# The forget gate's product of a two-layer float32 model moved out of the split weight stream

### What does this kernel compute?

```python
def even_mixer(h, w_in, b_f, g_v, w_s, b_s, g_qn, g_kn, w_out):   # h = rms_norm(x, g)
    z = h @ w_in                                  # 1024 x (1024 + 1536 + 8)
    uv = jax.nn.gelu(z[..., :2 * A_WIDTH])
    u, v = uv[..., :A_WIDTH], uv[..., A_WIDTH:]
    ...                                           # q, k, vv: 512 columns each
    f_logit = z[..., o + 3 * FOX_WIDTH:].astype(jnp.float32) + b_f.astype(jnp.float32)
    log_f = jax.nn.log_sigmoid(f_logit)
    y_a = chunk_gmlp(u, v, g_v, w_s, b_s)         # v normed, mixed over time inside blocks of 128
    y_b = forgetting_attention(q, k, vv, log_f).astype(h.dtype)
    return jnp.concatenate([y_a, y_b], axis=-1) @ w_out
```

### Which lines change?

The gate's eight weight columns are loaded by a DMA of their own, issued by ScalarE ahead of its other small loads, into a free part of `row_small`, and VectorE multiplies them by the norm's gain. Behind the first wide block TensorE multiplies them with `x` itself in native float32: eight products of 128 x 8 by 128 x 512, four on each of two rounds, and the four of a round on four column groups, whose sums lie on partitions 0, 32, 64 and 96 of one bank. VectorE adds the four partial sums. The gate's block, its load, its split and its two accumulator banks leave the stream.

```diff
@@ TensorE
+        def forget_gate():
+            operand()
+            bank = open_aux("gate")
+            for first in (0, 4):
+                for g in range(4):
+                    last = nc.tensor.matmul(bank[32 * g:32 * g + HEADS, :], w_gate[:, first + g, :], x[:, first + g, :],
+                                            start=first == 0, stop=first == 4)
+            last.then_inc(aux_ready, 1)
+
         wide_block(a_hi, a_lo, inside=even_sums, wait_from=0)
+        forget_gate()
         wide_block(a_hi, a_lo, between=even_roots)
         pe.wait_ge(in_even, 16 * 4)
         transposes("w_sp", [w_sp[:, g, :] for g in range(4)])
         token_blocks(a_hi, a_lo, TT, name="g")
-        wh, wl = block_in(KT, 8, whole=True)
-        bank = open_acc("f")
-        open_acc("f spare")
-        for k in range(KT):
-            last = exact(bank[0:8, :], wh[:, k, :], wl[:, k, :], a_hi[:, k, :], a_lo[:, k, :], k == 0, k == KT - 1)
-        last.then_inc(acc_ready, 2)
-        block_done(2)
         token_blocks(a_hi, a_lo, TT, name="q", inside=gmlps)
@@ VectorE
+        dve.wait_ge(in_gate, 16)
+        for_pe(V.tensor_tensor(w_gate, w_gate, small[:, 80:80 + KT].rearrange("p (k one) -> p k one", one=1)
+                               .to_broadcast([P, KT, HEADS]), ALU.mult))
         free_aux(V.tensor_copy(sums, take_aux()[:, 0:8]), again=True)
...
+        partial = take_aux()
+        step(V.tensor_copy(gate[:, :], partial[0:HEADS, :]))
+        for r in (32, 64, 96):
+            (free_aux if r == 96 else step)(V.tensor_tensor(gate[:, :], partial[r:r + HEADS, :], gate[:, :], ALU.add))
         free_aux(V.tensor_copy(rstd[:, :], take_aux()), again=True)
...
-        take_acc()
-        f_bank = acc[:, (n_acc[0] - 1) % 4, :]
-        take_acc()
-        ins = V.tensor_tensor(gate[:, :], f_bank[0:8, :], rstd[0:8, :], ALU.mult)
-        ins.then_inc(acc_free, 2)
...
+        step(V.tensor_tensor(gate[:, :], gate[:, :], rstd[0:8, :], ALU.mult))
@@ ScalarE
+        act.dma_start(w_gate, ins["e_w_in_2"][0].rearrange("(k p) c -> p k c", p=P)[:, :, 2560:2560 + HEADS]).then_inc(in_gate, 16)
...
             ins_.then_inc(g_scaled, 1)
-        split_next()
         given()
-        evac.next(2)
@@ SyncE
         token(w, 512)
-        wide(w, 2560, 8)
```

More of the change, by code:

```diff
@@ L324, in build @@
     row_small = put("row_small", [P, P])
+    w_gate = row_small[:, 64:128].rearrange("p (k h) -> p k h", k=KT)
     masks = at("masks", [P, 3 * P], F32R, offset=sq_at)
@@ L425, in build @@
     in_half = [sem(f"in_half{h}") for h in range(2)]
-    in_even, in_pool = sem("in_even"), sem("in_pool")
+    in_even, in_pool, in_gate = sem("in_even"), sem("in_pool"), sem("in_gate")
     in_x_again = sem("in_x_again")
@@ L434, in build @@
     assert DOWN[-1][1] == FT
-    FOX_BLOCK = 18 + FT + 12 + 11 + 2
+    FOX_BLOCK = 18 + FT + 12 + 10 + 2
     CROSS_BLOCKS = [FOX_BLOCK + 2, FOX_BLOCK + 2 + 8 + FT + 12 + 8 + 4]
@@ L1492, in _ @@
         dve.wait_ge(acc_free, acc_read.value())
-        take_acc()
-        f_bank = acc[:, (n_acc[0] - 1) % 4, :]
-        take_acc()
-        ins = V.tensor_tensor(gate[:, :], f_bank[0:8, :], rstd[0:8, :], ALU.mult)
-        ins.then_inc(acc_free, 2)
-        acc_read.next(2)
-        newest[0] = acc_read
-        settle()
+        step(V.tensor_tensor(gate[:, :], gate[:, :], rstd[0:8, :], ALU.mult))
         for_act(V.tensor_scalar(gate[:, :], gate[:, :], small[0:8, 0:1], None, ALU.add))
```

### What did one profiled run look like?

The page is one execution under the profiler, slowest core; times in us unless marked ns, Lnnn a source line. Parts: engine busy times, 40 slices in busy tenths (PEclk is TensorE's granted clock), DMA queues, the critical chain, the costliest instruction groups (busy, mean ns, idle before and its releaser), DMA issues.

```text
span 1932.9 us, 22931 instructions
## 1 busy us (share of the span) xinstructions
PE 1892.2 (98%) x8727; PEld 1550.2 (80%) x8727; DVE 955.1 (49%) x1252; ACT 694.7 (36%) x1019; POOL 925.5 (48%) x415
## 2 busy tenths in 40 slices
PE   7999899999999999999999999999999999999999
PEld 5777788888888878678788888888888878888887
DVE  6877965444421348555564444212955474444201
ACT  4555433223232345444542323222234642223221
POOL 3474654544445444545444444444445544544442
PEclk9999999999999999999999999999999999999999
DMA  4231123232323322114223323233233223232322
GB/s 156 88 104 66 66 66 107 89 107 89 95 90 101 114 69 87 45 66 130 67 87 97 98 88 105 81 100 111 87 117 122 67 87 109 87 108 87 98 85 78
DMA packets 165176, 178.93 MB, mean 93 GB/s; under 512 B 4696, under 2 KB 152656, under 8 KB 164849
## 3 DMA queue, kind: packets, MB, share of 16 engines
q1 hardware_dynamic: 162092, 172.10, 27.9%
q10 hardware_dynamic: 3013, 5.84, 0.9%
HBM read 175.83 MB, written 2.10 MB: 92 GB/s over the span
## 4 chain that ended last, share of the span: by engine, by line
PE 58%; issue 22%; POOL 11%; DVE 6%; ACT 2%; SPq 1%; POOLq 0%; DMA 0%; DVEq 0%; ACTq 0%
PE acc L520 18%; PE acc L522 18%; PE acc L521 18%; POOL w_lo L2311 10%; PE aux L597 1%; POOL prob_e L2399 1%; DVE prod L1338 1%; PE aux L655 0%; PE acc L881 0%; SPq L449 0%; PE aux L520 0%; PE aux L521 0%; PE aux L522 0%; DVE a_lo L1152 0%; POOL xp L2388 0%
## 5 line engine op out<-in xcount | busy, mean ns | idle before, releaser
L2311 POOL TENSOR_TENSOR w_lo<-w_raw,w_hi 128x1024 fp32r<-128x1024 f32 x326 | 802.8, 2485 | 889.7 <-ACT w_hi L1843 889.7
L520 PE MATMUL acc<-a_hi,w_hi 128*128 128x512 f32 (+1 forms) x1480 | 583.7, 394 | 4.9 <-POOL w_lo L2311 3.1
L521 PE MATMUL acc<-a_lo,w_hi 128*128 128x512 f32 (+1 forms) x1480 | 578.1, 391 | 0.0
L522 PE MATMUL acc<-a_hi,w_lo 128*128 128x512 f32 (+1 forms) x1480 | 578.0, 391 | 0.0
L1843 ACT ACTIVATE w_hi<-w_raw 128x1024 fp32r<-128x1024 f32 x326 | 327.0, 1051 | 448.3 <-PE acc L522 418.0
L520 PEld LDWEIGHTS acc<-a_hi,w_hi 128*128 128x128 f32 (+1 forms) x1480 | 278.4, 188 | 73.8 <-issue 6.8
L521 PEld LDWEIGHTS acc<-a_lo,w_hi 128*128 128x128 f32 (+1 forms) x1480 | 278.6, 188 | 59.2 <-issue 1.4
L522 PEld LDWEIGHTS acc<-a_hi,w_lo 128*128 128x128 f32 (+1 forms) x1480 | 278.3, 188 | 59.5
L520 PE MATMUL acc<-h_hi,w_hi 128*128 128x512 f32 x528 | 205.8, 390 | 0.0
L522 PE MATMUL acc<-h_hi,w_lo 128*128 128x512 f32 x528 | 205.4, 389 | 0.0
L521 PE MATMUL acc<-h_lo,w_hi 128*128 128x512 f32 x528 | 205.4, 389 | 0.0
(11 more groups left out here) (421 smaller groups left out, 2318.3 us busy)
## 6 DMA issues: line engine op xcount, KB each, us to landing
w_raw<-in_w_gate SPq DMA_DIRECT2D x22, 1024.0 KB, 5.1
w_raw<-in_w_up SPq DMA_DIRECT2D x22, 1024.0 KB, 5.1
w_raw<-in_w_down SPq DMA_DIRECT2D x16, 896.0 KB, 5.0
w_raw<-in_hy_w_in SPq DMA_DIRECT2D x12, 1024.0 KB, 4.9
w_raw<-in_ffn_w_gate SPq DMA_DIRECT2D x11, 1024.0 KB, 5.2
w_raw<-in_ffn_w_up SPq DMA_DIRECT2D x11, 1024.0 KB, 5.1
w_raw<-in_e_w_in SPq DMA_DIRECT2D x10, 1024.0 KB, 5.1
w_raw<-in_xa_wkv SPq DMA_DIRECT2D x8, 1024.0 KB, 5.1
```

Source lines behind the costliest of these rows:

```text
L520: nc.tensor.matmul(o, l_hi, r_hi, start=start, stop=False)
L521: nc.tensor.matmul(o, l_hi, r_lo, start=False, stop=False)
L522: return nc.tensor.matmul(o, l_lo, r_hi, start=False, stop=stop)
L2311: nc.gpsimd.tensor_tensor(w_lo[s][:, half], w_raw[s][:, half], w_hi[s][:, half].bitcast(F32), ALU.subtract)\
```

### What were the times without the change?

| what | value |
|---|---|
| median of 3 runs | 1933.84 us (1932.89 to 1934.69) |
| profiled execution: own time, span | 1934.72 us, 1932.9 us |
| TensorE matmul busy | 1892.2 us, 98% of the span |
| VectorE, ScalarE, GpSimd busy | 49%, 36%, 48% |
| DMA, mean over the span | 93 GB/s |
| TensorE busy from 664 to 735 us of the span | all 71 us |

### What was expected?

The prediction took TensorE, busy without a gap from 664 to 735 us, as the bound unless something made it wait. Its terms, -5.5 + 2.0 + 5.2 + 1.2 = +2.9, gave 1936.7 us, range 1934.5 to 1940.0.

### Faster or slower?

The kernel needs nearly the same time, 0.29% more.

The changed kernel took 1939.76 us (median of 8 runs, 1938.51 to 1941.02), beside 1933.83 us for the kernel before (8 runs, 1932.75 to 1935.42): 1.0029 times as long, interval 1.0021 to 1.0038. A second comparison, on a later occasion, gave 1940.12 us against 1934.33 us, 1.0028 (1.0016 to 1.0040). So the change costs 5.8 to 5.9 us.

The account below looks back on a forecast made before the run.

Parts of the forecast that it names:

- Removed, -5.5 us: On TensorE, the gate's 24 matmuls, from 711.42 to the first q matmul at 716.96, leave: 5.54 us less.
- Added, +2.0 us: On TensorE, eight native float32 products of 512 columns on four column groups: 1.9 us, 2.0 with the start of the block.
- VectorE's partial sums cost nothing: On VectorE, the partial sums fall in a time when it waited 6 us for TensorE, so they add nothing.
- The new wait, +5.2 us: Before the spatial products, TensorE arrives 5.54 us sooner, v's norm chain stays as long, so TensorE stands still about 5.2 us.
- The low clock, +1.2 us: After TensorE's stop of 5 us, a stretch at a lower granted clock was estimated to cost 1.2 us.
- The way to the other side: v's chain shrinks some 4 us through fewer ScalarE splits and no VectorE-GpSimd collision, ending at 1932 us; faster by over 0.2%: 0.04.

### Why was the prediction right, and where it was off?

**The forecast as a whole.** 1936.7 us were forecast with a range of 1934.5 to 1940.0, and 1939.8 us were measured, against 1933.8 before. The direction is right, and so are the wait and the low clock behind it, which make the loss. The number stands 0.2 us inside the upper edge of the range. 2 us of the measured loss come from things for which the forecast had no term, so that it did not fall outside was luck. A time within 0.2% of the kernel before got a chance of 0.63, a slower one 0.33, and the slower one came (0.29%).

**What bounds.** The prediction took TensorE as the bound of the stretch, since it was busy without a gap. It also said that this holds only while nothing else makes it wait, and that is the point of the case. TensorE came to the spatial products just when the chain that norms v on ScalarE and VectorE had ended (the scaling ended 0.25 us before they started, and a waiting TensorE starts 0.26 us after it). So the chain was the longer one as soon as TensorE's part shrank.

**The main cause.** Taking the gate's block out freed 5.54 us of TensorE, and TensorE then stood still for 5.41 us in front of the spatial products, because v becomes ready at the same distance behind the last g block as before. Nothing was gained, and the native product that replaced the block (1.90 us, 2.1 with its switch) and the low clock after the stop came on top. Two runs show it. With about 5.4 us of useless matmuls in the wait the kernel took 1935.4 us, less than without them (1939.8 us). With ScalarE's weight split taken out of the chain the wait fell to 1.78 us and the kernel took 1932.0 us, 8.1 us less than the changed kernel (1940.1 us then) and 2.3 less than the kernel before.

**Removed, -5.5 us.** Right; the gate's 24 matmuls are gone, and the q block follows the g block directly.

**Added, +2.0 us.** Right: 1.90 us for the eight products, about 2.1 us with the switch before and behind. It was worked out from attention products on two column groups, and four groups scaled as hoped. The distance of those products to the next matmul is 2.31 us (840.36 to 842.67) and not the 2.4 that the forecast names, which is their recorded duration; with it the estimate is 1.85 instead of 1.9. On one group they took 7.03 us, and the kernel 1944.2 us.

**VectorE's partial sums cost nothing.** Right: they ran from 678.9 to 681.7 us, in its wait for TensorE, of which 3.7 us were left behind them, and no wait of TensorE names them.

**The new wait, +5.2 us.** Right: 5.41 us. It was worked out from the distance between the end of the last g block and the end of the scaling, and that distance did not change.

**The low clock, +1.2 us.** Right in kind, too small. The clock was at 0.50 for the first 3.7 us of the work behind the stop, and the spatial products took 5.34 us up to the next matmul instead of 3.57, which is 1.8 us. A second low stretch, at 1512 us, cost 1.4 us more. The prediction looked only at the stretch right behind the stop. Filling the stop with work gave back about 4.9 us. That is 1.7 more than the 3.2 us located in these two stretches, but the comparison is uncertain by some 2.5 us, so it does not show that the stop cost more than these.

**From +2.9 to +5.9 us.** The wait was 0.2 us longer than forecast, the native product 0.1, the low clock behind the stop cost 0.6 more, the stretch at 1512 us 1.4, 0.2 us were there before the gate, and about 0.5 us lie outside the profiled span. The last belongs to the changed program and not to its waits: it is in every run of the kernels that hold the new gate product, and not where the old kernel only got its spatial products moved. Its cause was not looked for.

**The way to the other side,** a chain shorter by 4 us because ScalarE and GpSimd had less to split, did not happen: the split ahead of the last gelu stayed, it only was that of another block, and VectorE's first operation of the root collided with GpSimd's subtraction as before (1.85 us against 1.87). The price named for it was good. Once the split was moved out, the chain did shrink by 3.6 us and the kernel ended at 1932.0 us, where the prediction had 1932.

**What the first idea of a cure missed.** Moving the waiting products 24 matmuls later, in the changed kernel, gave 1939.1 us and not the 1930.4 us expected: q's norm on VectorE comes behind those products, and TensorE then waited 6.0 us for it. The move alone, in the kernel before, cost 7.3 us (1941.9 us). The schedule had two dependences with 0.3 us or less to spare, and delaying the start of the second turned it into the new wait.

**Open.** Whether the low stretch at 1512 us, 800 us behind the stop, is brought by it, and how. It was in all five profiles with a stop of 5.4 us or more and in none of the three without. But the low stretches differ from one execution to another without any stop: the kernel before took 1935.7 us at the median where its mean clock was 0.992 or 0.993 (13 of 38 executions), and 1933.2 where it was 0.996 (17). The profile with the split moved out has none of the low stretches at 830, 920 and 1512 us, though the kernel before has the first two; it is of a single fast execution.

### What carries over to other kernels?

An engine that is busy all the time is the bound only as far as the slack of the chains beside it. Before taking work off it, measure how early each operand that it waits for is ready; here it was next to nothing for one and 0.3 us for the next, and 5.5 us of saved matmuls were worth nothing. Shorten the chain together with the work: one split of 2.0 us moved behind the urgent operation turned a loss of 5.8 us into a gain of 2.3. And a stop of TensorE can cost more than its length (here 1.8 us more right behind it), so the work that hides a wait can be worth keeping until the wait is gone.

### What did the runs show of the hardware?

- A stop of 5.4 us put TensorE at 1.2 GHz from about 2.3 us after its start to some 3.7 us after its end. With the stop filled the clock stayed at 1.00, and so it did around a stop of 1.78 us.
- A low stretch of the clock can come while TensorE is recorded as busy: from 1512 to 1516 us the records show 4.00 of 4 us busy, in products of 512 columns, at a granted clock of 0.69. It began 1.4 us behind 24 products of one column. The same products ahead of it do not always bring it: in the kernel before the clock stayed at 1.00.
- Small operations of VectorE waited for GpSimd's subtractions: 1.85 us for an operation on 128 x 16 that takes 0.17 us elsewhere, and 2.63 for one on 8 x 512 that takes 0.41. A row sum of 0.69 us (717.34) that starts in the middle of such a subtraction (715.13 to 719.88) was not held up. The Trainium skill's page "SBUF — State Buffer", section "Who interferes with whom", has both: the two engines share a pair of ports that one holds for a whole instruction, and a reduction does not take it. The traces agree.
- Eight native float32 products of 128 x 8 by 128 x 512 took 1.90 us on four column groups and 7.03 us on one.
